# A 31-tap depthwise convolution in an eight-core encoder layer: all taps on VectorE, in two accumulators

## The chip, the cores and the metric

The program runs on the 8 cores of one Trainium2 chip. The metric is the device time in microseconds of the slowest core. Engines are named PE (TensorE), DVE (VectorE), ACT (ScalarE), POOL (GpSimd) and SP (SyncE, which only issues transfers here).

## The reference, cut to what matters

One encoder layer is computed for a prompt of 8192 tokens and for 8 short samples of 32 tokens. Its first half mixes a convolution branch with an attention branch:

```
u = x @ w_in
a, gate, q, k, v, zf = split(u)
glu = a * sigmoid(gate)                                  # 1024 channels
conv_in = concatenate([conv_hist, glu], time)            # 30 steps of history in front
ca = causal_dwconv(conv_in, w_conv, b_conv)              # 31 taps, one weight per channel and tap
ca = silu(layernorm(ca) over channels)
ob = forgetting_attention(q, k, v, zf)
x = LN1(alpha * x + concat(ca, ob) @ w_out)
x = LN2(alpha * x + cross_attention(x, memory) @ w_mo)
x = LN3(alpha * x + conv_ffn(x))
```

The change concerns only `causal_dwconv` with its 31 taps: y[c, t] = b[c] + sum over j = 0..30 of w[j, c] * conv_in[c, t + j], for 1024 channels.

## The kernel before

Each core owns 1024 prompt tokens and one sample; all large matrix products are local to the core. The layer runs in stages, and between stages there stands `P.barrier()`, at which every engine waits until all recorded work is done.

The convolution stands between two such barriers. Ahead of it, PE computes value and gate of the gated unit (L214, called through `mm`), ACT the sigmoid (L676) and DVE the product, which it writes to the tile `CIN` (L679). `CIN` holds 8 blocks `m` of 128 channels (the partitions), with 1118 float32 columns each: 30 columns of history or halo, 1024 own tokens, and the sample with its own history. 1088 output columns are computed from them.

The stage itself is the loop over `m` in lines 694 to 715. Before the change the 1088 columns are divided at `CS` = 896:

- Columns 0 to 895 are accumulated by DVE in one tile, `ACCA`: a `tensor_scalar` with weight and bias for tap 0 (L696), and 30 instructions `scalar_tensor_tensor` (L703), each of which computes ACCA = CIN[shifted by j] * w[j] + ACCA in place. The weight is a column of the tile `wc`, one value for each partition.
- Columns 896 to 1087 are accumulated by ACT and POOL together: ACT multiplies (L699 for tap 0, L707 for the others, into two alternating tiles `TMPC`), and POOL adds the product to `ACCB` (L710).
- Two ACT copies (L712, L714) write the results back to `CIN`, for the block's channels.

After the stage's barrier come the sums over channels for the layer norm (PE with a matrix of ones, L214 and L732), the normalisation on DVE (L750, L752) and silu on ACT (L755). After another barrier the attention stage begins, with memsets on DVE (L785 to L792).

The order of work on one engine is program order. `P.op` (L130 is the line that issues deferred operations through it) records for each tile which instruction wrote it last and which read it, puts a semaphore wait before an instruction for each dependence that its engine hasn't yet waited for (L97 and L99 are these waits), and increments the engine's semaphore when the instruction is done. It makes no difference between engines: where an instruction depends on an earlier one of its own engine, it waits for that one's semaphore value too. So each L703 waits for the completion of the L703 ahead of it, as it reads and writes the same tile.

Of the kernel before, what the change touches and what calls it, by code (L numbers as in the profile page):

```python
# [6 lines left out]
F32 = mybir.dt.float32  # L7
BF16 = mybir.dt.bfloat16
AF = mybir.ActivationFunctionType
ALU = mybir.AluOpType  # L10
# [228 lines left out]
def build_nc(stage=99):  # L239
# [59 lines left out]
    with ExitStack() as stack:  # L299
        P = Prog(nc, stack)  # L300
# [3 lines left out]
        for i in range(8):  # L304
# [26 lines left out]
             reads=[Bbfb], writes=[Bnbfb])  # L331
# [9 lines left out]
        try:  # L341
# [34 lines left out]
            with ExitStack() as ph:  # L376
# [18 lines left out]
                with ExitStack() as ph1:  # L395
# [9 lines left out]
                    for s in range(16):  # L405
# [6 lines left out]
                        if s == 2:  # L412
                            for g in range(2):
                                P.dma("pool", xT[:, :, g * 544:(g + 1) * 544], kp(xT_d[:, g * 544:(g + 1) * 544]),
                                      writes=[BxT])
                        kcol = (KC_OWN + (s - 14) * 512) if own else s * 512
                        CK(1 + s)
                        for pr in range(8):
# [6 lines left out]
                                  writes=[SCR["ktr"]], sembuf=Bkst)  # L425
                            if own:
# [3 lines left out]
                                      reads=[Bkf], writes=[OUTB["kTo"]], sembuf=Bkf)  # L430
                            kcnt += 1
                        vst, Bvst = VSTG[s % 2]
                        for tb in range(4):
# [19 lines left out]
                            if own:  # L453
# [4 lines left out]
                              reads=[Bvst], writes=[SCR["vr"]], sembuf=Bvst)  # L458
# [3 lines left out]
                with ExitStack() as ph2:  # L462
# [8 lines left out]
                    for pr in range(8):  # L471
# [8 lines left out]
                              writes=[SCR["ktr"]], sembuf=Bkst)  # L480
# [83 lines left out]
                with ExitStack() as ph3:  # L564
# [122 lines left out]
                          reads=BCIN, writes=[OUTB["convTo"]], sembuf=OUTB["convTo"])  # L687
                    CK(31)
                    with ExitStack() as ph3t:
                        CS = 896  # L690
                        NB_ = 1088 - CS
                        ACCA, BACCA = P.sbuf("ACCA", [128, CS], F32, ph3t)
                        ACCB, BACCB = P.sbuf("ACCB", [128, NB_], F32, ph3t)
                        TMPC = [P.sbuf(f"TMPC{i}", [128, NB_], F32, ph3t) for i in range(2)]
                        for m in range(8):
                            P.op("dve", lambda e: e.tensor_scalar(out=ACCA[:], in0=CIN[:, m, 0:CS], scalar1=wc[:, m, 0:1],  # L696
                                                                  scalar2=cv3[:, m, 0:1], op0=ALU.mult, op1=ALU.add),
                                 reads=[BCIN[m], Bwc, Bcv3], writes=[BACCA])
                            P.op("act", lambda e: e.activation(out=ACCB[:], in_=CIN[:, m, CS:1088], func=AF.Identity,  # L699
                                                               scale=wc[:, m, 0:1], bias=cv3[:, m, 0:1]),  # L700
                                 reads=[BCIN[m], Bwc, Bcv3], writes=[BACCB])
                            for j in range(1, 31):
                                P.op("dve", lambda e, j=j: e.scalar_tensor_tensor(  # L703
                                    out=ACCA[:], in0=CIN[:, m, j:j + CS], scalar=wc[:, m, j:j + 1], in1=ACCA[:],
                                    op0=ALU.mult, op1=ALU.add), reads=[BCIN[m], BACCA], writes=[BACCA])
                                tmp, Btmp = TMPC[j % 2]
                                P.op("act", lambda e, j=j: e.activation(out=tmp[:], in_=CIN[:, m, CS + j:1088 + j],  # L707
                                                                        func=AF.Identity, scale=wc[:, m, j:j + 1]),
                                     reads=[BCIN[m], Bwc], writes=[Btmp])
                                P.op("pool", lambda e: e.tensor_tensor(out=ACCB[:], in0=ACCB[:], in1=tmp[:], op=ALU.add),  # L710
                                     reads=[BACCB, Btmp], writes=[BACCB])
                            P.op("act", lambda e: e.copy(out=CIN[:, m, 30:30 + CS], in_=ACCA[:]), reads=[BACCA],  # L712
                                 writes=[BCIN[m]])
                            P.op("act", lambda e: e.copy(out=CIN[:, m, 30 + CS:1118], in_=ACCB[:]), reads=[BACCB],  # L714
                                 writes=[BCIN[m]])
                        P.barrier()
                    with ExitStack() as ph3b:
# [666 lines left out]
```

How the kernel before makes its waits and increments, by code:

```python
    def _wait(self, E, need):  # L90
        for key, (kind, ref, val) in need.items():
            if E.seen.get(key, 0) >= val:
                continue
            if kind == "e":
                src = self.eng[ref]
                ep, v = divmod(val - 1, EPOCH)
                E.h.wait_ge(src.sems[ep], v + 1)
            else:
                E.h.wait_ge(ref, val)
            E.seen[key] = val
# [18 lines left out]
    def op(self, e, fn, reads=(), writes=()):  # L119
        if DEAD[0]:
            return None
        if self.deferred is not None:
            rec = _Rec()
            fn(rec)
            calls = rec.calls
            def replay(h, calls=calls):
                inst = None
                for (name, a, k) in calls:
                    inst = getattr(h, name)(*a, **k)
                return inst
            self.deferred.append((e, replay, list(reads), list(writes)))
            return None
        E = self.eng[e]
        self._wait(E, self._deps(reads, writes))
        inst = fn(E.h)
        ep, v = divmod(E.count, EPOCH)
        if ep >= len(E.sems):
            E.sems.append(self.newsem(f"s_{e}{ep}"))
        inst.then_inc(E.sems[ep], 1)
        E.count += 1
        tok = ("e", e, E.count)
        for b in reads:
            b.r[e] = tok
        for b in writes:
            b.w[e] = tok
        return inst
```

## Time and profile before

| what | value |
|---|---|
| median of 2 timed runs | 5606.0 us (5584.59 and 5627.41) |
| time of the profiled execution | 5567.95 us |
| its span on the slowest core (core 5) | 5566.5 us |
| the other cores' spans | 5520.2 to 5565.0 us |
| PE busy | 4199.4 us, 75% of the span |
| DVE busy | 1635.4 us, 29% |
| ACT busy | 2092.7 us, 38% |
| POOL busy | 557.0 us, 10% |

The span is the time from the first to the last instruction of a core. Busy shares are averages over stages with different limits; what a stage waits for must be read in that stage. The trace used below is that of core 5. Its profiled execution was 1.5 us longer than its span, and 38 us (0.7%) shorter than the median of the timed runs.

### The profile page before, as it was taken

To read this page: it belongs to the slowest core of one execution; us is meant where nothing else is said; L and a number is where in the kernel's file an instruction comes from. 1 tells how busy PE (TensorE), PEld (TensorE's weight loads), DVE (VectorE), ACT (ScalarE), POOL (GpSimd) and SP (SyncE) were. 2 spreads that over 40 slices of the span, in tenths; PEclk is the share of its full clock that TensorE was granted. 3 is DMA by queue.
4 is the path that set the end of the run, shared out by engine and by line. 5 is a ranking of instruction groups with operands and counts; after the bars stand their busy time and mean duration, and the time that the engine had idled before them with its cause. 6 is when DMAs were issued, how large, how long until landed. Compare 5 with 4: busy or idle time off the path is not lost.

```text
span 5566.5 us, 77167 instructions; the slowest of 8 cores (5520.2 to 5566.5 us)
## 1 busy us (share of the span) xinstructions
PE 4199.4 (75%) x22376; PEld 1924.4 (35%) x22376; DVE 1635.4 (29%) x2182; ACT 2092.7 (38%) x4661; POOL 557.0 (10%) x584
## 2 busy tenths in 40 slices
PE   6999999568002699899989998265882699995992
PEld 2444444224001243434343433132330244442440
DVE  1111111165886411111111111421314355551005
ACT  0111101131333688989999890210103233330001
POOL 1000000220883000000000001000000000000000
PEclk9999999789556789999999899577895799997996
DMA  9757575710000521212121206566273433539533
GB/s 126 98 66 85 65 84 109 100 43 4 0 0 12 90 42 22 44 22 44 23 44 22 44 5 133 166 117 99 50 158 147 99 61 65 88 61 91 107 72 149
DMA packets 347768, 397.62 MB, mean 71 GB/s; under 512 B 81490, under 2 KB 301010, under 8 KB 336932
## 3 DMA queue, kind: packets, MB, share of 16 engines
q0 software_dynamic: 208336, 181.82, 23.3%
q1 hardware_dynamic: 139040, 210.85, 16.8%
q8 instruction: 212, 3.47, 0.3%
q14 instruction: 180, 1.47, 0.1%
HBM read 465.87 MB, written 108.57 MB: 103 GB/s over the span
## 4 chain that ended last, share of the span: by engine, by line
PE 59%; DVE 14%; DMA 12%; ACT 7%; issue 5%; another core or an unknown queue 1%; POOL 0%; DVEq 0%; SPq 0%; ACTq 0%; POOLq 0%
PE ps L214 33%; PE ps L824 10%; PE ps L842 7%; PE ps L1277 6%; ACT sb_PT L827 6%; DVE sb_ACCA L703 6%; DMA zscr<-sb_aZ 2%; DMA zscr<-sb_bZ 2%; DMA ktr<-sb_KSTG 1%; DVE sb_OS L873 1%; PE ps L877 1%; DMA kTo<-sb_KF 1%; DMA sb_ws<-w_mq 1%; PE ps L1013 1%
## 5 line engine op out<-in xcount | busy, mean ns | idle before, releaser
L827 ACT ACTIVATE sb_PT<-ps,sb_DALL 128x512 bf16<-128x512 f32 (+2 forms) x3200 | 1350.8, 581 | 138.4 <-PE ps L824 126.8
L824 PE MATMUL ps<-sb_QH,sb_KALL 128*128 128x512 bf16 (+2 forms) x3200 | 798.9, 313 | 168.6 <-DMA sb_QH<-qtr 83.6
L842 PE MATMUL ps<-sb_PT,sb_VH 128*65 128x512 bf16 (+2 forms) x3200 | 802.8, 311 | 32.3 <-ACT sb_PT L827 10.4
L214 PE MATMUL ps<-sb_X,sb_ws 128*128 128x512 bf16 (+1 forms) x4224 | 646.7, 312 | 48.0 <-DMA sb_X<-x2t 37.4
L842 PEld LDWEIGHTS ps<-sb_PT,sb_VH 128*65 128x65 bf16 x3200 | 342.3, 114 | 473.2 <-issue 406.4
L214 PE MATMUL ps<-sb_ws,sb_XJ 128*128 128x512 bf16 x2048 | 457.5, 382 | 23.2 <-DMA sb_ws<-w_in 10.6
L214 PE MATMUL ps<-sb_XJ,sb_ws 128*128 128x512 bf16 x2048 | 446.3, 380 | 36.7 <-DMA sb_XJ<-xrT 36.7
L824 PEld LDWEIGHTS ps<-sb_QH,sb_KALL 128*128 128x128 bf16 x3200 | 295.8, 99 | 459.9 <-issue 381.4
L214 PEld LDWEIGHTS ps<-sb_X,sb_ws 128*128 128x128 bf16 x4224 | 311.8, 97 | 382.9 <-issue 51.6
L864 DVE COPY sb_OS<-ps 65x512 f32<-65x512 f32 x64 | 27.3, 426 | 1077.8 <-PE ps L842 1077.3
L710 POOL TENSOR_TENSOR sb_ACCB<-sb_ACCB,sb_TMPC 128x192 f32<-128x192 f32 x240 | 298.1, 1242 | 226.2 <-ACT sb_TMPC L707 192.4
L703 DVE SCALAR_TENSOR_TENSOR sb_ACCA<-sb_CIN,sb_wc,sb_ACCA 128x896 f32<-128x896 f32 x240 | 308.1, 1284 | 26.4 <-DVE sb_ACCA L703 1.8
L214 PEld LDWEIGHTS ps<-sb_XJ,sb_ws 128*128 128x128 bf16 x2048 | 199.6, 98 | 275.9 <-issue 39.0
L214 PEld LDWEIGHTS ps<-sb_ws,sb_XJ 128*128 128x128 bf16 x2048 | 197.5, 98 | 258.4 <-issue 31.4
L214 PE MATMUL ps<-sb_CIN,sb_ones 128*128 128x512 f32 (+1 forms) x48 | 17.7, 525 | 354.8 <-ACT sb_CIN L714 354.8
L214 PE MATMUL ps<-sb_ws,sb_MIXT 128*128 128x512 bf16 (+1 forms) x1152 | 260.1, 388 | 14.6 <-DVE sb_aZ L1065 6.9
L356 ACT CAST sb_KSTG<-ps 128x512 bf16<-128x512 f32 x72 | 42.1, 585 | 526.6 <-DMA ktr<-sb_KSTG 482.0
L1277 PE MATMUL ps<-sb_ws,sb_ACTT 128*128 128x512 bf16 (+1 forms) x792 | 179.4, 382 | 68.0 <-DMA ffnTo<-sb_HOUT 62.6
L356 ACT COPY sb_HB<-ps 128x512 f32<-128x512 f32 x132 | 59.8, 453 | 378.5 <-PE ps L214 213.2
L831 POOL TENSOR_TENSOR sb_PT<-sb_PT,sb_trib 128x128 bf16<-128x128 bf16 (+2 forms) x160 | 59.4, 382 | 1404.5 <-PE ps L824 1225.0
L361 DVE CAST sb_KSTG<-ps 128x512 bf16<-128x512 f32 x56 | 38.7, 692 | 526.5 <-DMA ktr<-sb_KSTG 423.7
L707 ACT ACTIVATE sb_TMPC<-sb_CIN,sb_wc 128x192 f32<-128x192 f32 x240 | 108.3, 454 | 210.8 <-POOL sb_ACCB L710 210.8
(200 smaller groups left out, 3605.0 us busy)
## 6 DMA issues: line engine op xcount, KB each, us to landing
sb_ws<-w_up POOLq DMA_DIRECT2D x22, 2048.0 KB, 16.8
sb_XJ<-xrT POOLq DMA_DIRECT2D x14, 2048.0 KB, 29.7
sb_VH<-vr SPq DMA_DIRECT2D x16, 1072.5 KB, 10.2
vr<-sb_VSTG SPq DMA_DIRECT2D x16, 1040.0 KB, 19.8
sb_KALL<-ktr SPq DMA_DIRECT2D x16, 1028.2 KB
sb_ws<-w_in POOLq DMA_DIRECT2D x8, 2048.0 KB, 42.7
ktr<-sb_KSTG SPq DMA_DIRECT2D x128, 128.0 KB
sb_ws<-w_out POOLq DMA_DIRECT2D x4, 2048.0 KB, 35.8
```

Of the source, the lines that this page charges most:

```text
L214: inst = e.matmul(out, lhsT=l, rhs=r, start=(i == 0), stop=(i == n - 1))
L356: P.op("act", lambda e: e.copy(out=out, in_=in_), reads, writes)
L703: P.op("dve", lambda e, j=j: e.scalar_tensor_tensor(out=ACCA[:], in0=CIN[:, m, j:j + CS], scalar=wc[:, m, j:j + 1], in1=ACCA[:], op0=ALU.m ...
L707: P.op("act", lambda e, j=j: e.activation(out=tmp[:], in_=CIN[:, m, CS + j:1088 + j], func=AF.Identity, scale=wc[:, m, j:j + 1]), reads=[B ...
L710: P.op("pool", lambda e: e.tensor_tensor(out=ACCB[:], in0=ACCB[:], in1=tmp[:], op=ALU.add), reads=[BACCB, Btmp], writes=[BACCB])
L824: P.op("pe", lambda e: e.matmul(pss[0:nk, 0:w], lhsT=kal[:, kcol:kcol + nk], rhs=qh[:, q0 + qlo:q0 + nq], start=True, stop=True), reads=kr ...
L827: P.op("act", lambda e: e.activation(out=pt[0:nk, 0:w], in_=pss[0:nk, 0:w], func=AF.Exp, bias=DALL[0:nk, blk, h:h + 1], scale=1.0), reads= ...
L831: P.op("pool", lambda e: e.tensor_tensor(out=pt[0:nk, 0:nk], in0=pt[0:nk, 0:nk], in1=trib[0:nk, 0:nk], op=ALU.mult), reads=[Bpt, Btrib], w ...
L842: P.op("pe", lambda e: e.matmul(pso[0:65, qlo:nq], lhsT=vh[0:nk, blk, :], rhs=pt[0:nk, 0:w], start=(bi == 0), stop=(bi == nb - 1)), reads= ...
L873: P.op("dve", lambda e: e.reciprocal(out=osb[64:65, :nq], in_=osb[64:65, :nq]), reads=[Bosb], writes=[Bosb])
L877: P.op("pe", lambda e: e.matmul(pso[:, :nq], lhsT=ones32[64:65, :], rhs=osb[64:65, :nq], start=True, stop=True), reads=[Bosb, Bones32], wr ...
L1277: inst = e.matmul(ps[0:nt, :512], lhsT=ACTT[:, k0 + kc, c0:c0 + nt], rhs=wset[kt][0][:, kc, :], start=(kt == 0 and kc == 0), stop=(kt == 2 ...
```

## The change

All 1088 columns of every tap go to DVE. There are two accumulators, both 1088 columns wide: even taps go to `a0`, odd taps to `a1`. Tap 0 (with the bias) and tap 1 are `tensor_scalar` instructions, taps 2 to 30 are `scalar_tensor_tensor`, and one more `tensor_tensor` adds `a1` to `a0` at the end of each block. ACT copies the sum back in one instruction. The multiplications on ACT and the additions on POOL are gone. As consecutive taps write different tiles, the semaphore wait of a tap is now for the instruction two before it; the wait in front of the sum is still for the instruction just before it.

```
-                        CS = 896
-                        NB_ = 1088 - CS
-                        ACCA, BACCA = P.sbuf("ACCA", [128, CS], F32, ph3t)
-                        ACCB, BACCB = P.sbuf("ACCB", [128, NB_], F32, ph3t)
-                        TMPC = [P.sbuf(f"TMPC{i}", [128, NB_], F32, ph3t) for i in range(2)]
+                        ACC2 = [P.sbuf(f"ACCD{i}", [128, 1088], F32, ph3t) for i in range(2)]
                         for m in range(8):
-                            P.op("dve", lambda e: e.tensor_scalar(out=ACCA[:], in0=CIN[:, m, 0:CS], scalar1=wc[:, m, 0:1],
+                            a0, Ba0 = ACC2[0]
+                            a1, Ba1 = ACC2[1]
+                            P.op("dve", lambda e: e.tensor_scalar(out=a0[:], in0=CIN[:, m, 0:1088], scalar1=wc[:, m, 0:1],
                                                                   scalar2=cv3[:, m, 0:1], op0=ALU.mult, op1=ALU.add),
-                                 reads=[BCIN[m], Bwc, Bcv3], writes=[BACCA])
-                            P.op("act", lambda e: e.activation(out=ACCB[:], in_=CIN[:, m, CS:1088], func=AF.Identity,
-                                                               scale=wc[:, m, 0:1], bias=cv3[:, m, 0:1]),
-                                 reads=[BCIN[m], Bwc, Bcv3], writes=[BACCB])
-                            for j in range(1, 31):
-                                P.op("dve", lambda e, j=j: e.scalar_tensor_tensor(
-                                    out=ACCA[:], in0=CIN[:, m, j:j + CS], scalar=wc[:, m, j:j + 1], in1=ACCA[:],
-                                    op0=ALU.mult, op1=ALU.add), reads=[BCIN[m], BACCA], writes=[BACCA])
-                                tmp, Btmp = TMPC[j % 2]
-                                P.op("act", lambda e, j=j: e.activation(out=tmp[:], in_=CIN[:, m, CS + j:1088 + j],
-                                                                        func=AF.Identity, scale=wc[:, m, j:j + 1]),
-                                     reads=[BCIN[m], Bwc], writes=[Btmp])
-                                P.op("pool", lambda e: e.tensor_tensor(out=ACCB[:], in0=ACCB[:], in1=tmp[:], op=ALU.add),
-                                     reads=[BACCB, Btmp], writes=[BACCB])
-                            P.op("act", lambda e: e.copy(out=CIN[:, m, 30:30 + CS], in_=ACCA[:]), reads=[BACCA],
-                                 writes=[BCIN[m]])
-                            P.op("act", lambda e: e.copy(out=CIN[:, m, 30 + CS:1118], in_=ACCB[:]), reads=[BACCB],
+                                 reads=[BCIN[m], Bwc, Bcv3], writes=[Ba0])
+                            P.op("dve", lambda e: e.tensor_scalar(out=a1[:], in0=CIN[:, m, 1:1089], scalar1=wc[:, m, 1:2],
+                                                                  scalar2=None, op0=ALU.mult),
+                                 reads=[BCIN[m], Bwc], writes=[Ba1])
+                            for j in range(2, 31):
+                                ac, Bac = ACC2[j % 2]
+                                P.op("dve", lambda e, j=j, ac=ac: e.scalar_tensor_tensor(
+                                    out=ac[:], in0=CIN[:, m, j:j + 1088], scalar=wc[:, m, j:j + 1], in1=ac[:],
+                                    op0=ALU.mult, op1=ALU.add), reads=[BCIN[m], Bac], writes=[Bac])
+                            P.op("dve", lambda e: e.tensor_tensor(out=a0[:], in0=a0[:], in1=a1[:], op=ALU.add),
+                                 reads=[Ba0, Ba1], writes=[Ba0])
+                            P.op("act", lambda e: e.copy(out=CIN[:, m, 30:1118], in_=a0[:]), reads=[Ba0],
                                  writes=[BCIN[m]])
                         P.barrier()
```

## Rows read from the trace of the kernel before

**Rows 1.** The page: shares of the chain that ended last, by engine.

```profile
PE 59%; DVE 14%; DMA 12%; ACT 7%; issue 5%; another core or an unknown queue 1%; POOL 0%; DVEq 0%; SPq 0%; ACTq 0%; POOLq 0%
```

**Rows 2.** Busy time by engine in the stage and after: window, length, busy us (count), clock.

```profile
1378.00:1730.00 352.00, 0.19 (x1) 0.22 (x2) 314.65 (x252) 122.77 (x266) 298.10 (x240) 0.50 0.01 1
1730.00:1796.00 66.00, 37.85 (x96) 15.87 (x96) 23.16 (x22) 33.81 (x59) 0.00 (x0) 0.78 0.00 0
```

**Rows 3.** Waits in the stage: who waited for whom, us in total, times, longest.

```profile
PE ps L214 <- ACT sb_CIN L714: 354.8, 1, 354.8
ACT sb_TMPC L707 <- POOL sb_ACCB L710: 210.8, 224, 1.4
DVE sb_ACCA L696 <- ACT sb_CIN L712: 8.4, 7, 1.2
```

**Rows 4.** Chain that ended last, from 1376 to 1728 us, by line.

```profile
by line: DVE sb_ACCA L703 88.2%; issue 6.0%; ACT sb_CIN L712 2.2%; DVE sb_ACCA L696 1.7%; DVEq L97 1.5%; DVE sb_DALL L130 0.4%; DVE sb_CIN L679 0.1%; ACTq L97 0.1%; DVEq L99 0.0%; ACTq L99 0.0%
```

**Rows 5.** Timeline in the stage: start us, duration us, engine, line, operation.

```profile
1378.98 0.75 DVE L696 TENSOR_SCALAR sb_ACCA<-sb_CIN,sb_wc,sb_cv 128x896 f32<-128x896 f32 x1 [0.20 <-DVE sb_CIN L679]
1379.84 41.59 DVE L703 SCALAR_TENSOR_TENSOR sb_ACCA<-sb_CIN,sb_wc,sb_ACCA 128x896 f32<-128x896 f32 x30
...
1421.63 0.94 ACT L712 COPY sb_CIN<-sb_ACCA 128x896 f32<-128x896 f32 x1 [2.00 <-DVE sb_ACCA L703]
1422.68 0.75 DVE L696 TENSOR_SCALAR sb_ACCA<-sb_CIN,sb_wc,sb_cv 128x896 f32<-128x896 f32 x1 [1.25 <-ACT sb_CIN L712]
...
1424.25 0.87 POOL L710 TENSOR_TENSOR sb_ACCB<-sb_ACCB,sb_TMPC 128x192 f32<-128x192 f32 x1 [2.38 <-ACT sb_TMPC L707]
```

**Rows 6.** Single lines: count, duration ns min/median/max, first and last start.

```profile
L703 DVE SCALAR_TENSOR_TENSOR sb_ACCA<-sb_CIN,sb_wc,sb_ACCA x240: 1150/1291/1293, 1379.8 to 1726.5; 128x896 f32<-128x896 f32 x120
L696 DVE TENSOR_SCALAR sb_ACCA<-sb_CIN,sb_wc,sb_cv x8: 745/746/747, 1379.0 to 1685.1; 128x896 f32<-128x896 f32 x8
L552 DVE TENSOR_SCALAR sb_NF<-sb_NF x16: 745/754/1276, 1087.2 to 1241.7; 64x1024 f32<-64x1024 f32 x16
L712 ACT COPY sb_CIN<-sb_ACCA x8: 937/939/940, 1421.6 to 1727.9; 128x896 f32<-128x896 f32 x8
L714 ACT COPY sb_CIN<-sb_ACCB x8: 351/352/353, 1422.7 to 1729.0; 128x192 f32<-128x192 f32 x8
L750 DVE TENSOR_TENSOR sb_CIN<-sb_CIN,sb_MEAN x8: 1280/1284/1286, 1772.2 to 1790.4; 128x1088 f32<-128x1088 f32 x8
L994 DVE TENSOR_TENSOR sb_cZ<-sb_cZ,sb_cLNP x9: 2283/2293/2294, 5487.7 to 5556.5; 128x2048 f32<-128x2048 f32 x8, 34x2048 f32<-34x2048 f32 x1
L1230 DVE TENSOR_TENSOR sb_ACTT<-sb_CB x44: 1260/1261/1264, 4393.6 to 5034.2; 128x1058 bf16<-128x1058 f32 x44
```

**Rows 7.** The start of two steady taps, 1.30 us each in the chain.

```profile
1383.89 1.30 DVE sb_ACCA L703
1385.28 1.30 DVE sb_ACCA L703
```

**Rows 8.** Timeline of DVE in the normalisation after the convolution.

```profile
1774.85 1.28 DVE L750 TENSOR_TENSOR sb_CIN<-sb_CIN,sb_MEAN 128x1088 f32<-128x1088 f32 x1
1776.24 1.29 DVE L752 TENSOR_TENSOR sb_CIN<-sb_CIN,sb_RSTD 128x1088 f32<-128x1088 f32 x1
1777.45 1.28 DVE L750 TENSOR_TENSOR sb_CIN<-sb_CIN,sb_MEAN 128x1088 f32<-128x1088 f32 x1
```

**Rows 9.** Timeline of DVE in the feed-forward part's three-tap convolution; POOL computes nothing there.

```profile
4383.65 1.32 DVE L1218 SCALAR_TENSOR_TENSOR sb_CB<-sb_HB,sb_wff,sb_CB 128x1058 f32<-128x1058 f32 x1 [2.31 <-ACT sb_HB L1197]
4385.08 1.32 DVE L1222 SCALAR_TENSOR_TENSOR sb_CB<-sb_HB,sb_wff,sb_CB 128x1058 f32<-128x1058 f32 x1
4386.32 0.68 DVE L361 COPY sb_HB<-ps 128x512 f32<-128x512 f32 x1
```

**Rows 10.** The same three-tap convolution by line: its durations in ns.

```profile
L1218 DVE SCALAR_TENSOR_TENSOR sb_CB<-sb_HB,sb_wff,sb_CB x88: 1320/1321/1323, 4383.6 to 5031.4; 128x1058 f32<-128x1058 f32 x88
L1222 DVE SCALAR_TENSOR_TENSOR sb_CB<-sb_HB,sb_wff,sb_CB x88: 1320/1321/1323, 4385.1 to 5032.8; 128x1058 f32<-128x1058 f32 x88
```

## The prediction

> **What bounds the kernel now.** I read the page's chain first: PE carries 59% of the program, DVE 14% [rows 1]. Averages don't tell what a change to one stage is worth, so the next view is the busy time by engine in the stage [rows 2]. From 1378 to 1730 us PE does nothing, DVE is busy for 314.65 of 352 us, POOL for 298.10 and ACT for 122.77. Nearly nothing is transferred. PE's one wait in it is 354.8 us long and ends with the last copy to CIN [rows 3]. So the whole stage lies on the path, and only its own engines decide its length: some 6.3% of the 5566.5 us.
>
> DVE and POOL both look full. Which of them leads is told by two views. The chain through the stage goes 88.2% through the L703 instructions and not through POOL, with 6.0% of "issue" between them [rows 4]. And DVE's waits are 8.4 us for the copy, none for POOL, while ACT waits 210.8 us for POOL's tiles [rows 3]. DVE's chain of 30 dependent taps is the limit; the ACT and POOL part runs in step beside it. A block m repeats every 43.73 us: the first and last of 8 starts of L696 are 1379.0 and 1685.1, which is 306.1 us for 7 blocks [rows 6].
>
> **Inside one tap before.** The steady pitch is 1385.28 - 1383.89 = 1.39 us [rows 7]; from the two starts of L703 and its 30 instructions in 41.59 us [rows 5] it is 1.394 once the first, shorter one is set apart. It has two parts: the duration, 1.291 us in the median [rows 6], and about 0.10 us from its end to the start of the next, which waits for it.
>
> The duration itself is not the price of 896 columns alone. The fastest L703 takes 1.150 us [rows 6], and it is the first one of a block, ahead of POOL's steady rhythm (the second block's first addition comes at 1424.25, [rows 5]). So some 0.141 us of each tap goes with POOL's work beside it. The columns' own price bears that out: between 1088 and 2048 columns `tensor_tensor` grows from 1.284 to 2.293 us, 1.05 ns a column [rows 6].
>
> **One tap after: its duration.** The nearest row is L1218, the same operation with the same kinds of operands, 1058 columns and no POOL: 1.321 us [rows 10]. Thirty more columns at 1.05 ns give 1.352 us. From the other side, the uncontended L703 with 192 more columns gives 1.150 + 0.202 = 1.352 us. I take 1.352; the two agree, so its bounds are narrow (0.005 us either way). Odd and even shifts of the input cost the same: L1218 reads from an odd column and L1222 from an even one, both 1.321 us [rows 10].
>
> **One tap after: its pitch.** This is the open quantity. If a tap must wait for the one directly before, 1.352 + 0.104 = 1.456 us: L1222 follows L1218 by 4385.08 - 4383.65 = 1.43 at a duration of 1.32 [rows 9]. If it needn't, rows show the next instruction starting before the former's recorded end. L750 follows the L752 of another block by 1777.45 - 1776.24 = 1.21 us, while L752 follows the L750 that it depends on by 1.39 us [rows 8]: 0.08 us below the duration of 1.29 instead of 0.10 above it. The same for a tap instruction in front of an independent copy: 4386.32 - 4385.08 = 1.24 us at 1.32 [rows 9]. That gives 1.352 - 0.081 = 1.271 us.
>
> Two doubts remain. First, no row has two independent instructions of which the second also reads a per-partition weight. That reading costs 1.321 - 1.261 = 0.060 us (L1218 against L1230 of the same width, [rows 6, 10]). If it slips beneath the former instruction too, the pitch falls to 1.21, which is L750's [rows 8]; that is the low bound. Second, each tap still has a semaphore wait in front of it, for the tap two earlier. That one ended over a microsecond before, so I expect no price, but no row here shows such a wait; the high bound is the dependent pitch, 1.456. I take 1.271, as its row is the same operation.
>
> At this place a page speaks against the change. The rows show 1.21 without and 1.39 with a dependence at equal width [rows 8]. The Trainium skill, in "VectorE: DVE Perf Modes", section "The DRAIN you can't avoid", states that the next operation doesn't start until the pipe is empty, and that eight copies took 13.88 us with a semaphore after each and 13.88 us without, so that the semaphore costs nothing extra. By this the second accumulator would buy nothing. The trace doesn't agree with it. It is the first rival below.
>
> **The sum for one block.**
> - Tap 0, `tensor_scalar` with weight and bias: 0.746 us for 896 columns [rows 6]. Its growth per column is half of 1.05 ns, as L552 needs only 0.745 us for 1024 columns at its fastest, so 192 more cost 0.10: 0.846. Tap 1 doesn't depend on it: pitch 0.846 - 0.081 = 0.765. Bounds: 0.746 and 1.284 (L750's full rate).
> - Tap 1, one weight and no bias: L552 is that form, 0.745 us for 1024 columns at its fastest, so 0.779 for 1088, pitch 0.698. Bounds: 0.66 and 1.284.
> - Taps 2 to 29: 28 pitches of 1.271 = 35.59.
> - Tap 30, on which the sum depends: 1.352 + 0.104 = 1.456.
> - The sum of the two accumulators: L750's form, 1.284.
> - 0.20 from DVE's end to the copy: 1379.84 + 41.59 = 1421.43, copy at 1421.63 [rows 5].
> - ACT's copy: 0.939 for 896 columns, 0.352 for 192, so 0.834 ns a column, and 1.099 for 1088 [rows 6].
> - 0.11 from its end (1421.63 + 0.94) to tap 0 of the next block at 1422.68 [rows 5]. That wait exists as before: tap 0 overwrites the accumulator that the copy reads.
>
> Total: 0.765 + 0.698 + 35.59 + 1.456 + 1.284 + 0.20 + 1.099 + 0.11 = 41.20 us. Before it was 43.73. Eight blocks save 8 x 2.53 = 20.2 us. Of the terms of a tap: POOL's absence gives back 0.141, the 192 columns cost 0.202, the hidden wait gives 0.185, in sum 1.394 - 1.271 = 0.123; 28 of these (3.4 us) less the extra sum and what the ends lose.
>
> **What costs or gains nothing.** ACT's and POOL's work goes away, but DVE never waited for it [rows 3], so all of its value is the 0.141 already counted. After the last block the second copy of 0.352 us is gone and the first is 0.16 longer: 0.2 us once. The stages behind the barrier start earlier by the same amount on all engines: the layer norm's sums on PE, and later the memsets on DVE. Nothing can be late there in the stage's place, as no transfer runs through the stage (DMA share 0.01, [rows 2]) and the weights of the next stage are asked for after its barrier. The granted clock stands at 0.50 while PE is idle and 0.78 after [rows 2]; the idle time remains some 333 us, so I put no price on it.
>
> **Which time this is.** The profiled execution took 5567.95 us, the timed ones 5584.59 and 5627.41. From the profile: 5567.95 - 20 = 5548. From the median 5606.0: 5586. I take the middle one of the three times, 5585, and predict 5565 us.
>
> **The rivals.**
> 1. *The dependent pitch remains (slower than before).* If the empty pipe is waited for whatever the tiles, as the page's rule would have it, each of the 28 taps costs 1.456 instead of 1.271, and each of the two first instructions 0.185 more. That is 41.20 + 30 x 0.185 = 46.75 us a block, 3.02 above the 43.73 before, so 24 us slower in all: 5609 from the same base. Its place is the start of each tap, its price 0.185 us, and it decides from a pitch of about 1.36 us on, where the block's time equals the former. For it: L703 and L1222 show just this gap. Against it: L750 and L361, which start before their forerunner's end [rows 8, 9]. 18%.
> 2. *The weight's reading is hidden too.* Pitch 1.21: 28 x 0.061 = 1.7 us a block, 14 us more gain, 34 us in all: 5551. For it: nothing but the lack of a row; against it: L1222's duration contains the reading, and its pitch is 0.081 less as L752's is. 15%.
> 3. *The contention isn't POOL's.* If the 0.141 us belonged to something that remains (ACT's reads of CIN, or a later tap's form), a tap would last 1.49 and have a pitch of 1.41: 28 x 0.14 = 3.9 us a block more, 31 us in all, 11 us slower than before: 5596. Against it: L1218 has no such addition at 1.321 [rows 10]. 5%.
>
> My forecast has the remaining 62%: 20 us less. None of these reaches 2%, which is 112 us and about what a measurement of this kernel can tell from no change. A limit shows why: 31 passes over 1088 columns at 1.05 ns, even with nothing between them, are 35.4 us a block, 66 us below the present stage in all, 1.2%. And a loss of 112 us would need 0.5 us more in each tap than any row has. What is left for the outer cases, 1.5% each, is the spread of the times themselves (5568 to 5627).
>
> The range: low, rival 2 from the profiled time, 5568 - 34 = 5534; high, rival 1 from the median, 5606 + 24 = 5630.
>
> **What the profile after would show.** The L703 counterpart at about 1.352 us and a pitch of 1.27 (right), 1.46 (rival 1), 1.21 (rival 2) or a duration of 1.49 (rival 3). POOL at zero in the stage. The two `tensor_scalar` at 0.85 and 0.78 us. The block's repetition at 41.2 us, the wait of PE at about 334 us instead of 354.8, and each later stage as long as before. The prediction is wrong if the pitch of independent taps isn't 0.08 us below their duration, or if a stage behind the barrier changes its own length by more than the 20 us at stake, for which the trace gives no reason.

## The result, and the profile after

The change makes the kernel 0.44% faster: the ratio of the time after to the time before is 0.9956, with a 95% interval from 0.9940 to 0.9972. The medians of all timed runs are 5702.11 us after (35 runs, 5546.82 to 5928.11) and 5680.77 us before (34 runs, 5575.58 to 5958.95). About half the runs of either kernel take 100 to 370 us longer than the rest and are left out of the ratio; in those of the changed kernel the cores of one or both dies show a mean granted TensorE clock of 0.79 to 0.85 instead of 0.87. The 15 shortest runs of before lie at 5576 to 5595 us, the middle one at 5586; the 16 shortest of after lie at 5547 to 5596 us, the middle at 5563. They are 23 us apart; the interval of the ratio is a gain of 16 to 34 us.

The profiled execution of the changed kernel took 5562.94 us; its longest span is 5561.6 us, on core 6. Its page gives the busy times and the chain that ended last:

```profile
PE 4223.1 (76%) x22376; PEld 1930.3 (35%) x22376; DVE 1634.1 (29%) x2190; ACT 1985.0 (36%) x4405; POOL 252.5 (5%) x344
...
PE 59%; DMA 11%; issue 10%; DVE 9%; ACT 8%; another core or an unknown queue 1%; POOL 0%; DVEq 0%; ACTq 0%; SPq 0%; POOLq 0%
```

POOL has lost 304 us (two different cores are compared, 5 and 6) of work and ACT 108 us, while DVE is busy for as long as before (1635.4 us). DVE's share of the chain fell from 14% [rows 1] to 9%, and "issue", time in which the engine waited for nothing that the profile shows, rose from 5% to 10%. I read that as naming, not as time: the DVE instructions now overlap, and the chain no longer steps from the end of one to the start of the next. Between 1376 and 1728 us, 73.9% of the chain is "issue" and 12.1% the tap instructions (L702), though DVE is busy for 318 of the stage's 332 us.

The busy time in the stage and behind it (window, length, busy us and count of PE, weight loads, DVE, ACT, POOL, then clock, DMA share, GB/s) answers to [rows 2]:

```profile
1380.00:1712.00 332.00, 1.13 (x23) 1.00 (x20) 318.27 (x269) 10.16 (x12) 0.00 (x0) 0.51 0.01 1
1712.00:1778.00 66.00, 39.24 (x96) 16.90 (x94) 23.16 (x22) 32.95 (x57) 0.00 (x0) 0.76 0.00 0
```

The stage's waits (who waited for whom: us, times, longest) answer to [rows 3]:

```profile
PE ps L214 <- ACT sb_CIN L707: 330.9, 1, 330.9
DVE sb_ACCD L694 <- ACT sb_CIN L707: 9.1, 7, 1.4
```

The reader is to see that PE's one wait is 330.9 us long instead of 354.8. The normalisation behind the barrier has the same work. From the end of the stage's last copy to the start of its last instruction it takes 63.9 us here and 62.5 before: of what the stage lost, it takes back 1.4 us at most. Every core of either kernel has one of these two lengths, within 0.4 us.

One block on the timeline (start us, duration us) answers to [rows 5]:

```profile
1384.56 0.85 DVE L694 TENSOR_SCALAR sb_ACCD<-sb_CIN,sb_wc,sb_cv 128x1088 f32<-128x1088 f32 x1 [0.20 <-DVE sb_CIN L679]
1385.32 0.78 DVE L697 TENSOR_SCALAR sb_ACCD<-sb_CIN,sb_wc 128x1088 f32<-128x1088 f32 x1
1386.01 36.69 DVE L702 SCALAR_TENSOR_TENSOR sb_ACCD<-sb_CIN,sb_wc,sb_ACCD 128x1088 f32<-128x1088 f32 x29
1422.81 1.29 DVE L705 TENSOR_TENSOR sb_ACCD<-sb_ACCD 128x1088 f32<-128x1088 f32 x1
...
1424.25 1.10 ACT L707 COPY sb_CIN<-sb_ACCD 128x1088 f32<-128x1088 f32 x1 [43.19 <-DVE sb_ACCD L705]
1425.45 0.85 DVE L694 TENSOR_SCALAR sb_ACCD<-sb_CIN,sb_wc,sb_cv 128x1088 f32<-128x1088 f32 x1 [1.35 <-ACT sb_CIN L707]
```

And by line (count, duration ns min/median/max, first and last start), to [rows 6]:

```profile
L702 DVE SCALAR_TENSOR_TENSOR sb_ACCD<-sb_CIN,sb_wc,sb_ACCD x232: 1342/1343/1347, 1386.0 to 1707.3; 128x1088 f32<-128x1088 f32 x116
L694 DVE TENSOR_SCALAR sb_ACCD<-sb_CIN,sb_wc,sb_cv x8: 845/846/847, 1384.6 to 1670.5; 128x1088 f32<-128x1088 f32 x8
```

29 taps last 36.69 us from the first start to the last end. Less the last one's duration, (36.69 - 1.343) / 28 = 1.262 us from tap to tap: 0.081 below the duration. A block repeats every (1670.5 - 1384.6) / 7 = 40.84 us, 2.89 less than 43.73, and 8 blocks give 23.1 us. That agrees with the 23 us between the times.

### The profile page after: what moved, and what is told of

Read it like the earlier page. It is cut to its first block, busy times and chain, and to the rows that moved or that the text cites. A ratio compares the mean times of both kernels' runs of the same rounds, so it can differ in the third digit from the quotient of the medians.

```text
span 5561.6 us, 75717 instructions; the slowest of 8 cores (5496.8 to 5561.6 us)
## 1 busy us (share of the span) xinstructions
PE 4223.1 (76%) x22376; PEld 1930.3 (35%) x22376; DVE 1634.1 (29%) x2190; ACT 1985.0 (36%) x4405; POOL 252.5 (5%) x344
## 4 chain that ended last, share of the span: by engine, by line
PE 59%; DMA 11%; issue 10%; DVE 9%; ACT 8%; another core or an unknown queue 1%; POOL 0%; DVEq 0%; ACTq 0%; SPq 0%; POOLq 0%
PE ps L214 33%; PE ps L817 10%; PE ps L835 7%; PE ps L1270 6%; ACT sb_PT L820 6%; DMA ktr<-sb_KSTG 2%; DMA zscr<-sb_bZ 2%; PE ps L870 1%; DMA zscr<-sb_aZ 1%; DVE sb_OS L866 1%; DMA kTo<-sb_KF 1%; DMA sb_ws<-w_mq 1%; DVE sb_ACCD L702 1%; PE ps L1006 1%
## 5 line engine op out<-in xcount | busy, mean ns | idle before, releaser
L702 DVE SCALAR_TENSOR_TENSOR sb_ACCD<-sb_CIN,sb_wc,sb_ACCD 128x1088 f32<-128x1088 f32 x232 | 293.6, 1344 | 0.0
L214 PE MATMUL ps<-sb_CIN,sb_ones 128*128 128x512 f32 (+1 forms) x48 | 18.0, 531 | 330.9 <-ACT sb_CIN L707 330.9
L1270 PE MATMUL ps<-sb_WD,sb_ACTT 128*128 128x512 bf16 (+1 forms) x792 | 177.2, 379 | 5.4 <-PE ps L1270 1.2
L214 PE MATMUL ps<-sb_xT,sb_WQA 128*128 128x512 bf16 (+1 forms) x768 | 132.4, 333 | 56.7 <-DVE sb_VF L361 25.7
L1211 DVE SCALAR_TENSOR_TENSOR sb_CB<-sb_HB,sb_wff,sb_CB 128x1058 f32<-128x1058 f32 x88 | 116.3, 1321 | 182.1 <-ACT sb_HB L1190 97.7
```

Source lines behind the costliest of these rows:

```text
L214: inst = e.matmul(out, lhsT=l, rhs=r, start=(i == 0), stop=(i == n - 1))
L702: P.op("dve", lambda e, j=j, ac=ac: e.scalar_tensor_tensor(out=ac[:], in0=CIN[:, m, j:j + 1088], scalar=wc[:, m, j:j + 1], in1=ac[:], op0= ...
L1211: P.op("dve", lambda e: e.scalar_tensor_tensor(out=cb[:, :], in0=hb[:, 1:1059], scalar=wff[:, ci, 1:2], in1=cb[:, :], op0=ALU.mult, op1=AL ...
L1270: inst = e.matmul(ps[0:nt, :512], lhsT=ACTT[:, k0 + kc, c0:c0 + nt], rhs=wset[kt][0][:, kc, :], start=(kt == 0 and kc == 0), stop=(kt == 2 ...
```

## The experiments

Each ratio compares a version with runs of the kernel before on the same chip. Where only one to three runs were made, the trace alone is used. The block's repetition (the starts of its tap 0, seven blocks apart) is the measure throughout, and beside it the pitch, the time from the start of one tap to the start of the next.

**One accumulator, all columns on DVE.** The mirror of the change: the columns moved, the dependence kept.

```
-                            P.op("dve", lambda e: e.tensor_scalar(out=a1[:], ...
-                            for j in range(2, 31):
-                                ac, Bac = ACC2[j % 2]
+                            for j in range(1, 31):
+                                ac, Bac = ACC2[0]
...
-                            P.op("dve", lambda e: e.tensor_tensor(out=a0[:], in0=a0[:], in1=a1[:], op=ALU.add),
-                                 reads=[Ba0, Ba1], writes=[Ba0])
```

> All 1088 columns on DVE as in the changed kernel, but in one accumulator, so each tap depends on the one before; no sum of two accumulators. Theory (the second accumulator hides the wait between taps): duration stays 1.343 us, pitch rises from 1.262 to 1.343 + 0.104 = 1.447 us, a block takes 0.95 + 29 x 1.447 + 1.343 + 0.20 + 1.10 + 0.11 = 45.7 us against 40.86 with two and 43.73 before: 16 us slower than the kernel before, 39 us slower than the changed one. Rival (the gain came from POOL's silence, the accumulators buy nothing): pitch stays at 1.26, and without the extra sum a block takes 39.8 us, 31 us faster than before.

Its six runs (5619.46 to 5830.32 us) give no ratio, so the kernel was run again for its time:

> The version with one accumulator once more, for its time: its trace shows a pitch of 1.456 us and a block of 45.96 us, so 8 x (45.96 - 43.73) = 18 us (0.3%) more than the kernel before and 41 us (0.7%) more than the changed one. If the stage's length goes into the time one for one, the ratio to the kernel before is 1.003; if something else in the changed kernel gave the gain, it is 0.996 as there.

The trace of these later runs: DVE's timeline, and then the two lines (count, duration ns min/median/max, first and last start).

```profile
1402.29 0.85 DVE L694 TENSOR_SCALAR sb_ACCD<-sb_CIN,sb_wc,sb_cv 128x1088 f32<-128x1088 f32 x1 [0.20 <-DVE sb_CIN L679]
1403.25 43.57 DVE L699 SCALAR_TENSOR_TENSOR sb_ACCD<-sb_CIN,sb_wc,sb_ACCD 128x1088 f32<-128x1088 f32 x30
```

```profile
L699 DVE SCALAR_TENSOR_TENSOR sb_ACCD<-sb_CIN,sb_wc,sb_ACCD x240: 1350/1352/1354, 1403.3 to 1767.6; 128x1088 f32<-128x1088 f32 x120
...
L694 DVE TENSOR_SCALAR sb_ACCD<-sb_CIN,sb_wc,sb_cv x8: 845/846/849, 1402.3 to 1724.1; 128x1088 f32<-128x1088 f32 x8
```

The pitch is (43.57 - 1.352) / 29 = 1.456 us, the block (1724.1 - 1402.3) / 7 = 45.97. The duration itself is 1.352, 9 ns more than with two accumulators. The ratio to before is 1.0028 (0.9987 to 1.0070): it includes 1, but it lies clear of the changed kernel's 0.9940 to 0.9972. So the rival that POOL's silence alone made the gain is out: without the second accumulator the move of the columns costs 8 x 2.24 = 18 us.

**Two accumulators, POOL still at work.** The other half alone: DVE keeps 896 columns.

```
+                        ACC2 = [(ACCA, BACCA), P.sbuf("ACCA1", [128, CS], F32, ph3t)]
...
+                                ac, Bac = ACC2[j % 2]      # tap 1 a tensor_scalar, then in turn
...
+                            P.op("dve", lambda e: e.tensor_tensor(out=ACCA[:], in0=ACCA[:], in1=ACC2[1][0][:], op=ALU.add),
```

> The kernel before with its division at 896 columns and with ACT and POOL at work, only that DVE's taps alternate between two accumulators of 896 columns, with one tensor_tensor at the end. Theory (the wait's price and POOL's contention add up independently): duration 1.291, pitch 1.291 - 0.081 = 1.21 us, block 0.67 + 0.60 + 28 x 1.21 + 1.40 + 1.08 + 0.20 + 0.94 + 0.11 = 38.9 us, 39 us faster than before and so 16 us faster than the changed kernel. Rival A (POOL is a bound of its own): taps of POOL at a pitch of 1.39 us hold the block at some 43 us, time as before. Rival B (POOL got its reads in the gap between DVE's dependent taps; with no gap the two block each other): DVE's duration rises above 1.40 us, or POOL's does and POOL's chain ends last.

DVE's and POOL's lines (count, duration ns, starts), and DVE's first block on the timeline:

```profile
L710 DVE SCALAR_TENSOR_TENSOR sb_ACCA<-sb_CIN,sb_wc,sb_ACCA x232: 1143/1472/1480, 1460.4 to 1807.7; 128x896 f32<-128x896 f32 x116
...
L717 POOL TENSOR_TENSOR sb_ACCB<-sb_ACCB,sb_TMPC x240: 792/1252/1276, 1460.1 to 1809.8; 128x192 f32<-128x192 f32 x120
...
L697 DVE TENSOR_SCALAR sb_ACCA<-sb_CIN,sb_wc,sb_cv x8: 745/746/746, 1459.1 to 1767.7; 128x896 f32<-128x896 f32 x8
```

```profile
1460.37 40.52 DVE L710 SCALAR_TENSOR_TENSOR sb_ACCA<-sb_CIN,sb_wc,sb_ACCA 128x896 f32<-128x896 f32 x29
```

The theory fell. A tap doesn't last 1.291 but 1.472 us, though it has the same columns; its pitch is (40.52 - 1.472) / 28 = 1.395, what it was with one accumulator (1.394). The block takes (1767.7 - 1459.1) / 7 = 44.09 us, and the ratio is 1.0041 (0.9998 to 1.0084). Beside POOL the second accumulator is worth nothing: what the wait gives back, DVE loses in its duration. POOL's duration stayed at 1.25 us, so of rival B the first half holds, and rival A's result (no gain) does as well.

**The kernel before without POOL's additions** (the last 192 columns of each block keep only tap 0).

```
-                                P.op("pool", lambda e: e.tensor_tensor(out=ACCB[:], in0=ACCB[:], in1=tmp[:], op=ALU.add),
-                                     reads=[BACCB, Btmp], writes=[BACCB])
```

> The kernel before with POOL's additions left out (the last 192 columns of each block keep only tap 0). ACT still multiplies, now unpaced, at some 0.5 us a tap, so beside DVE's first 10 to 12 taps of each block. Theory (the 0.141 us is POOL's contention): all L703 take 1.150 us, pitch 1.254, block 43.73 - 29 x 0.141 = 39.6 us, 33 us less in the stage. Rival (ACT's reads of the same tile are the cause): the taps beside ACT stay at 1.291, the later ones fall to 1.150. Rival (neither): all stay at 1.291.

DVE's lines, and its first block on the timeline:

```profile
L703 DVE SCALAR_TENSOR_TENSOR sb_ACCA<-sb_CIN,sb_wc,sb_ACCA x240: 1150/1151/1154, 1406.0 to 1721.1; 128x896 f32<-128x896 f32 x120
...
L696 DVE TENSOR_SCALAR sb_ACCA<-sb_CIN,sb_wc,sb_cv x8: 746/746/748, 1405.1 to 1683.4; 128x896 f32<-128x896 f32 x8
```

```profile
1406.00 37.57 DVE L703 SCALAR_TENSOR_TENSOR sb_ACCA<-sb_CIN,sb_wc,sb_ACCA 128x896 f32<-128x896 f32 x30
```

All 240 taps take 1.151 us, those beside ACT's multiplications too, at a pitch of (37.57 - 1.151) / 29 = 1.256 us, and the block 39.76 us instead of 43.73. The 0.141 us was POOL's, not ACT's.

**POOL and ACT without DVE's taps** (896 columns of each block keep only tap 0; the edit takes out the L703 instruction).

> The kernel before with DVE's taps 1 to 30 left out: ACT multiplies and POOL adds as before, 192 columns, with no reads by DVE beside them (896 columns keep only tap 0). It asks whose pace the 1.394 us between taps was. With one accumulator (before) and with two, DVE's pitch beside POOL was the same 1.394 to 1.395 us, which the sum of an own price of DVE and a fixed price of contention does not explain. Theory M (mutual: each engine's reads hold up the other): POOL's addition falls to the 0.79 to 0.87 us of its fastest ones and its pitch to about 1.0 us. Theory P (POOL's own chain has this pace, and DVE is held to it through the shared reads): POOL's duration stays near 1.25 us and its pitch at 1.39 us with DVE idle.

One block of POOL's timeline, and the line:

```profile
1430.98 21.78 POOL L707 TENSOR_TENSOR sb_ACCB<-sb_ACCB,sb_TMPC 128x192 f32<-128x192 f32 x30 [1.79 <-ACT sb_TMPC L704]
```

```profile
L707 POOL TENSOR_TENSOR sb_ACCB<-sb_ACCB,sb_TMPC x240: 582/587/596, 1407.1 to 1594.4; 128x192 f32<-128x192 f32 x120
```

POOL's addition takes 0.587 us without DVE's taps and 1.25 us beside them, its pitch (21.78 - 0.587) / 29 = 0.73 us and 1.39. Theory M holds: the two hold each other up, POOL far more than DVE. POOL's own chain was never the limit. That it is their reads that collide, as the theory has it, this run doesn't show.

**Two accumulators, POOL with 64 columns.** The edit is `CS = 1024` in the split version above.

> The two accumulators together with ACT and POOL, the division moved from 896 to 1024 columns, so that POOL adds only 64 columns. DVE alone would need 1.276 us a tap, pitch 1.195. Theory (DVE is held to POOL's pace, which falls with its columns): the pitch falls from 1.395 to between 1.20 and 1.26 us and the block to between 38.9 and 40.6 us, at or below the changed kernel's 40.86. Rival (every POOL instruction costs DVE a fixed 0.3 us, whatever its width): duration about 1.58, pitch 1.50 us, block 47 us, 26 us slower than the kernel before.

The lines, and DVE's first block on the timeline:

```profile
L710 DVE SCALAR_TENSOR_TENSOR sb_ACCA<-sb_CIN,sb_wc,sb_ACCA x232: 1333/1335/1345, 1398.6 to 1718.1; 128x1024 f32<-128x1024 f32 x116
...
L717 POOL TENSOR_TENSOR sb_ACCB<-sb_ACCB,sb_TMPC x240: 387/1115/1118, 1398.0 to 1718.5; 128x64 f32<-128x64 f32 x120
...
L697 DVE TENSOR_SCALAR sb_ACCA<-sb_CIN,sb_wc,sb_cv x8: 811/812/814, 1397.2 to 1681.5; 128x1024 f32<-128x1024 f32 x8
```

```profile
1398.64 36.59 DVE L710 SCALAR_TENSOR_TENSOR sb_ACCA<-sb_CIN,sb_wc,sb_ACCA 128x1024 f32<-128x1024 f32 x29
```

A tap lasts 1.335 us, with a pitch of (36.59 - 1.335) / 28 = 1.259: within the expected band, at its upper end. Its first and last tap 0 start at 1397.2 and 1681.5 us, so a block takes 40.6 us, as good as the changed kernel's 40.84. The ratio to before is 0.9916 (0.9887 to 0.9946). The rival of a fixed 0.3 us for each POOL instruction is out (contention costs 1.335 - 1.276 = 0.06 us here, where 1.276 is an estimate, 1.343 us less 64 columns at 1.05 ns). But the time falls by more than the stage does: 8 x 3.1 = 25 us are 0.45%, a ratio of 0.9955 that lies just outside the interval. What the rest is, no run shows, and with six runs I don't count this version as better than the changed kernel.

**A constant in place of the weight column** in taps 2 to 30, so that the weights are not the reference's: `scalar=0.1` for `scalar=wc[:, m, j:j + 1]`.

> The changed kernel with a constant 0.1 in place of the weight column in taps 2 to 30 (so the convolution is computed with wrong weights). Theory (reading the per-partition weight is a part of each instruction that the former one does not hide): duration falls from 1.343 to about 1.283 us and the pitch from 1.262 to 1.20, block 40.86 - 28 x 0.06 = 39.2 us, the stage 14 us shorter. Rival (the reading is hidden under the former instruction): duration falls, the pitch stays at 1.262.

The first block on the timeline, and the line:

```profile
1391.48 34.95 DVE L702 SCALAR_TENSOR_TENSOR sb_ACCD<-sb_CIN,sb_ACCD 128x1088 f32<-128x1088 f32 x29
```

```profile
L702 DVE SCALAR_TENSOR_TENSOR sb_ACCD<-sb_CIN,sb_ACCD x232: 1280/1286/1293, 1391.5 to 1698.8; 128x1088 f32<-128x1088 f32 x116
```

The duration falls to 1.286 us and the pitch to (34.95 - 1.286) / 28 = 1.202. Both fall by 0.06, so nothing of the weight's reading is hidden under the former instruction.

**Three accumulators.** `ACC2[j % 3]`, tap 2 as a third `tensor_scalar`, one more sum.

> The changed kernel with three accumulators: the wait in front of a tap is for the instruction three before it, and one more tensor_tensor at the end. Theory (with two accumulators the wait is already free): duration 1.343 and pitch 1.262 stay; tap 2 as tensor_scalar gains 0.57 us a block and the additional dependent sum costs 1.40, so the block takes 41.7 us, the stage 7 us longer. Rival (the wait for the instruction two before still costs a part of the 0.081): pitch falls below 1.25, and the block is no longer than 40.9.

The first block on DVE's timeline:

```profile
1406.05 35.43 DVE L706 SCALAR_TENSOR_TENSOR sb_ACCD<-sb_CIN,sb_wc,sb_ACCD 128x1088 f32<-128x1088 f32 x28
1441.58 1.29 DVE L709 TENSOR_TENSOR sb_ACCD<-sb_ACCD 128x1088 f32<-128x1088 f32 x1
1442.98 1.29 DVE L711 TENSOR_TENSOR sb_ACCD<-sb_ACCD 128x1088 f32<-128x1088 f32 x1
```

The pitch is (35.43 - 1.347) / 27 = 1.262 us, the same, though the duration is 1.347 us in the median and not 1.343. The wait for the instruction two before costs nothing, and the third accumulator only adds its dependent sum (41.7 us a block, as expected).

**Three of the eight blocks on PE.** If the stage lies on the path only by its own engines, idle PE can take a part.

```
+                                P.op("act", lambda e, j=j: e.activation(out=dg[:, j - 8 * g, :], in_=IDF[:], func=AF.Identity,
+                                                                        scale=wc[:, m, j:j + 1]),
+                                     reads=[BIDF, Bwc], writes=[Bdg])
...
+                                for j in taps:
+                                    for (c0, n), (ps, _) in zip([(0, 512), (512, 512), (1024, 64)], pst[m]):
+                                        inst = e.matmul(ps[:, :n], lhsT=dg[:, j - 8 * g, :], rhs=CIN[:, m, j + c0:j + c0 + n],
+                                                        start=(j == 0), stop=(j == 30))
...
-                        for m in range(8):
+                        for m in range(5):
```

> The changed kernel with 3 of the 8 channel blocks given to PE, which is idle in the stage: each tap is a matmul with a diagonal float32 matrix of the tap's weights (built by ACT, 93 instructions), accumulated in PSUM. A 512-column float32 matmul of two passes takes 2 x 0.44 us in the layer norm's sums, so a tap of 1088 columns some 1.9 us and three blocks 93 x 1.9 = 175 us; DVE's five blocks take 5 x 40.9 = 204 us. If the stage is bound by its own engines alone, as the prediction reads it, it shrinks from 327 to 205 us: 122 us faster than the changed kernel, 145 us (2.6%) faster than before. Rival: PE starts at 1.2 GHz or the float32 passes are slower than in the sums, PE becomes the bound at over 3 us a tap (280 us), 45 us faster than the changed kernel only.

The ratio is 0.9786 (0.9715 to 0.9856), some 120 us less than before where 145 were expected. The interval, 81 to 160 us, includes the 145; that the stage is longer than expected is told by the trace. The timeline of PE and ACT says why, and the stage's waits after it:

```profile
1399.06 18.43 PE L713 MATMUL ps<-sb_CIN,sb_DG 128*128 128x512 f32 x48 [7.94 <-ACT sb_DG L706]
1417.65 15.73 PE L713 MATMUL ps<-sb_CIN,sb_DG 128*128 128x512 f32 x48
1439.93 18.49 PE L713 MATMUL ps<-sb_CIN,sb_DG 128*128 128x512 f32 x48 [6.55 <-ACT sb_DG L706]
...
1611.11 1.88 ACT L719 ACTIVATE sb_CIN<-ps,sb_cv 128x512 f32<-128x512 f32 x3 [42.32 <-PE ps L713]
1612.89 1.09 ACT L740 COPY sb_CIN<-sb_ACCD 128x1088 f32<-128x1088 f32 x1
```

```profile
PE ps L713 <- ACT sb_DG L706: 26.2, 4, 7.9
```

A group of eight taps takes 15.73 us, so a tap 1.97 us, close to the 1.9 expected. PE waited 26 us in four places for matrices that ACT built late, since ACT itself stood waiting to copy DVE's results (72 us) and PE's (91 us). Behind such a wait PE was also slow: the groups behind the first two took 18.43 and 18.49 us. The clock shows it (window, length, then as above):

```profile
1399.00:1403.00 4.00, 3.94 (x7) 1.90 (x7) 4.00 (x5) 3.02 (x8) 0.00 (x0) 0.50 0.20 33
1417.60:1433.40 15.80, 15.73 (x48) 7.93 (x48) 15.70 (x14) 0.00 (x0) 0.00 (x0) 1.00 0.00 0
```

The granted clock was 0.50, the level of 1.2 GHz, in the first 4 us behind a wait of 7.9 us, and 1.00, the level of 2.4 GHz, in the second group. Against that group's pace the four stretches behind the waits lost 10.5 us together, beside the 18.3 us of the three waits that lie within PE's work. DVE's last sum starts at 1599.1 us, PE ends at 1611. The last version changes ACT's order of work and gives the matrices a fourth tile:

> The version with three blocks on PE again, computing the same, with ACT's order of work changed: the diagonal matrices of three groups are built in each of the first four blocks of DVE in four tiles instead of three, and PE's results are copied behind DVE's. In the first version PE waited 26 us for ACT's matrices and ended last, at 1611 us, with DVE done at 1600. Expected: PE waits under 10 us, ends before DVE, DVE's five blocks (5 x 40.9 = 204 us) are the bound, the stage is 11 to 13 us shorter than in the first version, and the whole 130 us (2.4%) faster than the kernel before. Rival (PE is slowed by DVE's reads or its clock, not by the waits): PE still ends last, no change from the first version's 0.979.

The waits of PE in the stage, and the end of the stage on the timelines of PE, DVE and ACT:

```profile
PE ps L714 <- ACT sb_DG L707: 7.9, 1, 7.9
```

```profile
1561.60 29.67 PE L714 MATMUL ps<-sb_CIN,sb_DG 128*128 128x512 f32 x90
...
1602.23 1.29 DVE L742 TENSOR_TENSOR sb_ACCD<-sb_ACCD 128x1088 f32<-128x1088 f32 x1
...
1603.61 1.10 ACT L746 COPY sb_CIN<-sb_ACCD 128x1088 f32<-128x1088 f32 x1 [39.74 <-DVE sb_ACCD L742]
1604.61 1.87 ACT L725 ACTIVATE sb_CIN<-ps,sb_cv 128x512 f32<-128x512 f32 x3
```

PE now waits once, only its first group is slow (18.60 us), and it ends at 1591.3, DVE at 1603.5. DVE's reads are the same as in the version before, so they were not what held PE up. The stage runs from tap 0 at 1400.54 to the last copies at 1606.5: 206 us, 121 less than the changed kernel's 327. The ratio to before is 0.9717 (0.9674 to 0.9760), the fastest of all versions.

## Why the prediction was right and wrong

**The stage on the path: right.** 23 us less in the stage came with 23 us less in the time (16 to 34). The versions with PE confirm it from the other side with six times the amount: 144 us less of stage than before (350 to 206), 2.83% of 5586 = 158 us less of time, with an interval of 134 to 182.

**The pitch without dependence: right in its mechanism, 9 ns off in its size.** The step "1.352 - 0.081 = 1.271 us" took the duration from L1218, L1222 and L703, which all start after a wait for ACT or for the instruction ahead. Without such a wait an instruction lasts 9 ns less, 1.343 against 1.352 between the two versions; L750 against L752 in [rows 8] shows the same, 1.28 against 1.29. The 0.081 was exact. 28 x 0.009 x 8 = 2 us of the 3 us missing in "8 x 2.53 = 20.2". About half of the rest is the time from the last sum to the copy, 0.15 us where I had 0.20 (8 x 0.05 = 0.4 us). The ends of the block were right: 0.85, 0.78, 0.11 and 1.10 us. The whole stage was forecast at 20 us and came to 23.

**POOL's contention: the source right, its price good only in the order in which it was booked.** The prediction booked POOL's absence at 0.141, the columns at 0.202 and the hidden wait at 0.185, as if each had a price of its own. Taken in that order the runs bear all three out: without POOL's additions the pitch falls from 1.394 to 1.256 us (0.138), with all columns on DVE it rises to 1.456 (0.200), and the second accumulator takes it to 1.262 (0.194). In another order they don't hold, as the four corners say:

| block, us | one accumulator | two accumulators |
|---|---|---|
| 896 columns on DVE, 192 on ACT and POOL | 43.73 | 44.09 |
| all 1088 columns on DVE | 45.97 | 40.84 |

Either half alone makes the block longer, by 0.36 and 2.24 us; both together make it 2.89 shorter. The sum for the change came out right all the same, and not by luck: POOL is silent in its last state, and the rows that gave the 1.352 and the 0.081 were free of its contention. For the second accumulator alone, beside POOL, I would have said, and did say before its run, 38.9 instead of 44.09.

**The rivals.** Rival 1, the dependent pitch whatever the tiles, is refuted by the pitch of 1.262 against 1.456 us at equal width. The Trainium skill's statement in "VectorE: DVE Perf Modes", section "The DRAIN you can't avoid", that a semaphore after each operation costs nothing extra, measured there on eight copies, doesn't hold for these instructions: here an instruction that waits for the one just before and works on its tile costs 0.19 us more. (The section itself adds that a next operation that isn't held starts earlier.) Rival 2 (the weight's reading hidden) is refuted by the constant's run, rival 3 (contention not from POOL) by the run without POOL. The forecast and the three rivals already had all of the 100%, so nothing was left for the 1.5% of each outer case.

**Where it was wrong: "Which time this is".** This is the step that failed. I predicted 5565 us in a range of 5534 to 5630, and the median is 5702.11. The step took three times of the kernel before, 5568, 5585 and 5627, for the whole spread of its executions, and built base and range on them. What the runs showed in its place: of 34 runs of that same kernel 17 lie over 5700 us, up to 5958.95, and its median, 5681 us, lies outside my range too. No experiment here asks what makes half of the executions that much longer, and that stays open; that the change isn't the cause is shown by the kernel before. As a ratio, the forecast was 5565 / 5585 = 0.9964, inside the measured 0.9940 to 0.9972. So it is the level that was missed, not the effect. With times so far apart the median of some 35 runs says nothing of a change of 0.4%: it is 5702 after against 5681 before, though the ratio has the kernel faster.

**What stays open.** The versions change two things at once between taps: whether an instruction waits for the one just before, and whether it works on the same tile. No run separates them, so the 0.19 us belong to the two together. And why DVE and POOL settle at 1.395 us is not known. By an estimate, an independent tap of 896 columns without POOL would have a pitch of 1.151 - 0.009 - 0.081 = 1.06 us, and an addition without DVE's taps has 0.73. The Trainium skill, in "SBUF — State Buffer", section "Who interferes with whom", states that a DVE instruction with two SBUF inputs contends with a GpSimd instruction that reads SBUF, and calls the contention for their shared ports an exclusive lock. The contention is what the runs show; that it lies in the reads is shown by none. If each shut the other out for a whole instruction, the two pitches would add up to 1.79 us; the measured 1.395 lies between the longer of them and their sum, so neither is shut out for the whole of the other's instruction. No run here separates the reads within an instruction.

## What to carry to other kernels

In a chain of in-place instructions, look first at the pitch against the duration: where the pitch is longer, each instruction waits for its forerunner, and a second accumulator makes it shorter than the duration (here 1.456 to 1.262 us), as long as no other engine's work holds it up, as POOL's did here. A helper engine can cost the main one as much as it takes off it; test the two halves of such a change apart, since neither predicts the other. And when the span shows an engine idle for a whole stage, as PE here, moving work to it is worth far more than polishing the busy one (2.8% for both together, 0.4% for the change alone).

## What the runs showed of the hardware that was not expected

- A DVE instruction that waits for the one just before is not only started 0.10 us after its end, but also recorded 9 ns longer (1.352 against 1.343 us for 1088 columns).
- POOL's `tensor_tensor` of 192 float32 columns takes 0.587 us without DVE's taps and 1.25 us beside DVE's two-input instructions; one of 64 columns still takes 1.115 us beside them. Its duration there hardly tells its own work.
- With POOL beside it, DVE's pitch was 1.394 us with one accumulator and 1.395 with two, though the durations were 1.291 and 1.472 us.
- PE's float32 matmuls with diagonal matrices ran at 1.97 us for 1088 columns and a tap. A group of eight taps behind a wait of 7.9 or 6.6 us took 18.43 or 18.49 us instead of 15.73; behind the first of these waits the granted clock was 0.50 (1.2 GHz) for 4 us, and 1.00 (2.4 GHz) in the next group.
